# Output weights in a region of their own, four row buffers and five more PSUM banks for the first token group, last casts released by its mixers

## The chip, the cores and the metric

The kernel runs on all eight cores of one Trainium2 chip. Each core computes one of eight batch items by itself; nothing is exchanged. A time is the device time in microseconds (us) of the slowest core, from one execution. A core has a tensor engine (PE; PEld are its weight loads), a vector engine (DVE), a scalar engine (ACT), a GpSimd engine (POOL), and SP, which here issues nearly all plain DMAs. Every engine runs its instructions in the order in which they stand; a DMA issued by SP, ACT or POOL is executed by the core's 16 DMA engines, and whoever needs its data waits on a semaphore. PE's results go to eight PSUM banks of 128 x 512 float32.

## What is computed

One layer of an encoder block, S = 4096 tokens of D = 1024 per core, bf16 matmuls with float32 sums:

```python
h = rms_norm(x, g_mix);  u = h @ w_in + b_in            # GLU pair | q | k | v
v = a * sigmoid(gate);   y = conv31(v) + b_dw            # depthwise over tokens, 512 channels
y_conv = silu(layer_norm(y))
y_attn = windowed_gqa(rope(q), rope(k), v, sink)         # blocks of 128 against 3 neighbours
x += concat(y_conv, y_attn) @ w_out + b_out
x += memory_cross_attention(rms_norm(x), rms_norm(mem))  # 4 heads, 256 memory rows
x += (silu(h2 @ w_gate) * (h2 @ w_up)) @ w_down          # h2 = rms_norm(x), D_FF = 2816
out = rms_norm(x, g_final)
```

## The kernel before

The program is recorded once as a list of operations with what they read and write, and then ordered by `arrange`, a list scheduler with a cost table: it fixes the order of every engine's instructions and, from the dependences, the waits. No order is decided on the chip.

**Phase A** (tiles of 128 tokens, 32 tiles and two of `mem`): load x through five buffers `xt` (`load_x`), normalise, transpose, project with `w_in`; rotary on q and k. Results go to scratch tensors in DRAM: `s_v` (the GLU output), `s_q`, `s_k`, `s_vv` per group of four tiles. `load_vw` reads windows of `s_v` back for the convolution, six loads of 7 x 128 rows; `prefetch(0)` reads q, k, v of the first group back. Both reads stand on SP's queue, between the x loads.

**Casts.** Weights arrive as float32. 27 DMAs on POOL's queue (`next_cast`) write bf16 copies to DRAM: 8 of `s_mem`, 2 of `s_out`, 11 of `s_gu`, 6 of `s_wd`. Thirteen are released in phase A, three in the convolution, two after the memory weights, and the last nine (numbers 18 to 26) one by one by the first nine `up` matmul groups of the first FFN. Each is issued when the operation recorded last before it is done (`after=[sc.ops[-1]]`), and from number 3 on also when cast k-3 has landed.

**Convolution.** Matmuls (line 774) with band matrices that `build_t` makes; DVE adds the bias (782) and two DMAs for each quarter of the channels write `s_y`: `y0` (6 blocks, 294 KB) and `y1` (36 blocks, 1764 KB). The quarter's buffer is `yq`; the row buffers `yt` of the first group lie in it, so `y_load` waits for `y1` of the last quarter.

**Memory weights.** `mem_steps` folds the memory projections: WK (line 858), VW (16 matmul groups of two, evacuated in turn by DVE, line 887, and ACT, 885), all through one PSUM bank, number 4. Its last step, `ld_wo`, loads the output weights WO (2 MB, `s_out`) into the region that the memory weights' ring had.

**Groups.** Eight groups of 512 tokens. `p_chains(g)` is a group's mixer: LayerNorm and silu of the convolution (`ln_stat`, `ln_z`, `ln_tr`, `ln_silu`; `y_load` of row tiles of `s_y` through two buffers `yt`; the reciprocal root is a POOL `pow`), attention (`scores`, `smax`, `exps`, `ptr`, `pv`), `out_proj`, memory attention (`mem_chain`), and the norm for the FFN. `f_steps(g)` is its FFN: 22 units of gate and up, then the down projection (line 1430), weights through a ring of four 1 MB slots (`ring_load`). In the order, the FFN of group g runs with the mixer of group g+1 between its matmuls. The mixer of group 0 has no FFN beside it. It works with three PSUM banks (5, 6, 7); banks 0 to 3 are the FFN's, and bank 4 joins when the groups begin.

## Time and profile before

| | us |
|---|---|
| three runs | 2136.15, 2026.98, 2015.66; median 2026.98 |
| the profiled execution | 2019.87, the slowest core's span 2018.6 |
| spans of the eight cores | 1975.7 to 2018.6 |
| PE busy | 1854.5 of 2018.6 (92%) |
| DVE, ACT, POOL busy | 1110.2, 872.1, 122.4 |

Of the 40 slices of the page, PE is at 9 tenths or more in nearly all from the 13th on; the ones before hold the losses:

```profile
PE   3969998975775999999999999999999999999997
PEclk7989998977897999999999999999999999999999
DMA  8999864677079415331622353163316324521532
```

A slice is 50.5 us and a digit is tenths (9 is 90% or more). PEclk is the tensor engine's granted clock. Phase A takes slices 1 to 7, the convolution the next one and a half, the memory weights and group 0's mixer end in the 12th.

### The profile page before, as it was taken

Reading aid. Unit: us, or ns where it says so; the run is one execution under the profiler, and the core shown is the slowest. Engines: PE = TensorE matmul, PEld = TensorE weight load, DVE = VectorE, ACT = ScalarE, POOL = GpSimd, SP = SyncE. Lnnn points to the kernel's source line nnn. Section 1 sums busy time; section 2 is a strip of 40 time slices with the busy share of each in tenths; the row PEclk is TensorE's granted clock in tenths of the full one; section 3 lists DMA queues with packets and bytes.
Section 4 is the critical chain, followed back from the end, with each engine's and each line's share of the span. In section 5 each row is a group of like instructions: output and inputs, shape, how many; then the busy total and the mean of one; then the engine's idle time right before and its main releaser. Section 6 shows DMA issues by size and latency. Waiting matters only on the chain.

```text
span 2018.6 us, 34398 instructions; the slowest of 8 cores (1975.7 to 2018.6 us)
## 1 busy us (share of the span) xinstructions
PE 1854.5 (92%) x11516; PEld 970.1 (48%) x11516; DVE 1110.2 (55%) x2430; ACT 872.1 (43%) x1761; POOL 122.4 (6%) x206
## 2 busy tenths in 40 slices
PE   3969998975775999999999999999999999999997
PEld 2535556842332544454454455445544544544443
DVE  4746665755353545754764485457547644754432
ACT  4534543543532453544455344535444553545210
POOL 2100000001001000000000000000000000000000
PEclk7989998977897999999999999999999999999999
DMA  8999864677079415331622353163316324521532
GB/s 246 185 205 196 203 157 153 150 202 227 0 128 151 142 48 200 133 120 58 230 105 82 124 205 118 50 213 131 108 58 230 105 80 131 178 100 58 188 141 100
DMA packets 80934, 284.71 MB, mean 141 GB/s; under 512 B 7159, under 2 KB 38777, under 8 KB 62872
## 3 DMA queue, kind: packets, MB, share of 16 engines
q1 hardware_dynamic: 73592, 237.74, 36.4%
q0 software_dynamic: 2560, 27.99, 9.8%
q10 hardware_dynamic: 4608, 16.78, 2.0%
q8 instruction: 95, 1.56, 0.3%
q14 instruction: 79, 0.65, 0.1%
HBM read 273.16 MB, written 65.10 MB: 168 GB/s over the span
## 4 chain that ended last, share of the span: by engine, by line
PE 76%; DMA 9%; issue 5%; DVE 5%; ACT 2%; SPq 1%; DVEq 0%; ACTq 0%; POOL 0%; POOLq 0%
PE bank L365 51%; PE bank L1430 15%; PE bank L373 5%; PE bank L774 2%; DMA arena<-s_y 2%; PE bank L1071 2%; SPq L355 1%; DMA arena<-w_in 1%; DMA arena<-s_gu 1%; DMA arena<-s_out 1%; ACT arena L386 1%; PE bank L1075 1%; DMA arena<-x 1%; DMA s_q<-arena 1%; PE bank L508 1%
## 5 line engine op out<-in xcount | busy, mean ns | idle before, releaser
L365 PE MATMUL bank<-arena 128*128 128x512 bf16 (+1 forms) x5724 | 1287.5, 377 | 23.4 <-ACT arena L1289 4.9
L365 PEld LDWEIGHTS bank<-arena 128*128 128x128 bf16 x5724 | 555.3, 99 | 629.8 <-issue 62.2
L1430 PE MATMUL bank<-arena 128*128 128x512 bf16 x1408 | 323.2, 379 | 0.6 <-DVE arena L1441 0.6
L386 ACT ACTIVATE arena<-arena 128x1024 bf16<-128x1024 f32 x130 | 137.2, 1056 | 309.8 <-DVE arena L1441 148.6
L1105 ACT ACTIVATE arena<-bank,asm 128x384 bf16<-128x384 f32 (+1 forms) x256 | 146.6, 573 | 157.4 <-DVE asm L1093 120.0
L1430 PEld LDWEIGHTS bank<-arena 128*128 128x128 bf16 x1408 | 133.7, 98 | 149.7 <-issue 7.5
L1396 ACT ACTIVATE arena<-bank 128x512 f32<-128x512 f32 x176 | 105.1, 597 | 214.1 <-PE bank L365 211.0
L373 PE MATMUL bank<-ident,arena 128*128 128x128 bf16 x2080 | 157.4, 224 | 39.1 <-DVE arena L632 15.3
L373 PEld LDWEIGHTS bank<-ident,arena 128*128 128x128 bf16 x2080 | 136.8, 100 | 85.4 <-issue 52.3
L1089 DVE TENSOR_REDUCE asm<-bank 128x1 f32<-128x384 f32 (+1 forms) x256 | 139.7, 546 | 57.2 <-PE bank L1075 49.8
L392 POOL TENSOR_TENSOR stat<-stat,mhalf 128x1 f32<-128x1 f32 x130 | 79.2, 610 | 1390.3 <-DVE stat L390 1354.9
L1401 DVE SCALAR_TENSOR_TENSOR arena<-arena,bank 128x512 f32<-128x512 f32 x176 | 119.6, 683 | 78.3 <-ACT arena L1396 77.7
L1196 DVE TENSOR_TENSOR arena<-bank,arena 128x512 f32<-128x512 f32 x128 | 88.3, 690 | 119.4 <-PE bank L365 117.8
L396 ACT ACTIVATE arena<-arena,stat 128x1024 bf16<-128x1024 f32 x98 | 112.4, 1147 | 88.4 <-POOL stat L392 88.0
L1407 DVE SCALAR_TENSOR_TENSOR arena<-arena,bank 128x512 bf16<-128x512 f32 x176 | 120.1, 685 | 38.3 <-PE bank L365 36.0
L1071 PE MATMUL bank<-arena 128*128 128x384 bf16 (+1 forms) x256 | 82.2, 333 | 48.3 <-ACT arena L1105 15.9
L1135 ACT COPY arena<-bank 128x1024 bf16<-128x1024 bf16 x94 | 90.2, 1019 | 51.2 <-PE bank L373 51.1
L1441 DVE TENSOR_TENSOR arena<-bank,arena 128x512 f32<-128x512 f32 x64 | 39.8, 684 | 120.5 <-PE bank L1430 120.5
L1125 DVE TENSOR_SCALAR arena<-arena,asm 128x384 bf16<-128x384 bf16 (+1 forms) x256 | 80.6, 315 | 12.1 <-DVE arena L1125 0.5
L1264 DVE TENSOR_REDUCE msm<-bank 128x2 f32<-128x512 f32 x64 | 44.3, 692 | 64.6 <-PE bank L365 64.4
L1272 ACT ACTIVATE arena<-bank,msm 128x256 bf16<-128x256 f32 x128 | 60.7, 474 | 29.9 <-DVE msm L1267 20.3
L1309 DVE TENSOR_TENSOR arena<-bank,vecs_sb 128x1024 bf16<-128x1024 bf16 x32 | 39.1, 1222 | 60.0 <-PE bank L373 60.0
(85 smaller groups left out, 1286.2 us busy)
## 6 DMA issues: line engine op xcount, KB each, us to landing
arena<-s_gu SPq DMA_DIRECT2D x88, 1024.0 KB, 6.0
arena<-x SPq DMA_DIRECT2D x64, 512.0 KB, 8.2
arena<-s_wd SPq DMA_DIRECT2D x32, 1024.0 KB, 4.9
out<-arena ACTq DMA_DIRECT2D x32, 512.0 KB, 3.7
arena<-s_wd SPq DMA_DIRECT2D x16, 768.0 KB, 4.6
s_gu<-w_gate_up POOLq DMA_DIRECT2D x11, 1024.0 KB, 10.2
s_mem<-w_memory POOLq DMA_DIRECT2D x8, 1024.0 KB, 13.6
arena<-s_mem SPq DMA_DIRECT2D x8, 1024.0 KB, 7.8
```

The costliest lines, as they stand in the source:

```text
L365: ins = nc.tensor.matmul(out_ap, l, r, start=(k == 0), stop=(k == n - 1))
L373: ins = nc.tensor.transpose(o, i_, ident[:])
L386: sc.op("act", lambda: nc.scalar.activation(junk, src, AF.Square, accum_out=st[:, 0:1]), reads=[srcb], writes=[junkb, stb], cost=1.26)
L396: sc.op("act", lambda: nc.scalar.activation(dst, src, AF.Copy, scale=st[:, 2:3]), reads=[srcb, stb], writes=[dstb], cost=1.16)
L1071: ins = nc.tensor.matmul(bk[:, w0:w1], qT[:, pp, t * P:(t + 1) * P], kz[:, h2, t * P + w0:t * P + w1], start=True, stop=False)
L1089: sc.op("dve", lambda bk=bk, h2=h2: nc.vector.tensor_reduce(a[:, 0, 2 * pp + h2:2 * pp + h2 + 1], bk[:, w0:w1], mybir.AxisListType.X, ALU. ...
L1105: sc.op("act", lambda bk=bk, hh=hh: nc.scalar.activation(Pt[:, hh, w0:w1], bk[:, w0:w1], AF.Exp, bias=a[:, 1, hh:hh + 1], scale=0.125, acc ...
L1135: sc.op("act", lambda: nc.scalar.copy(PTt[k], pst), reads=[bkb], writes=[PTt_b[k]], cost=1.02)
L1396: sc.op("act", lambda: nc.scalar.activation(ta, bk[:], AF.Tanh, scale=0.5), reads=[bkb], writes=[tb])
L1401: sc.op("dve", lambda: nc.vector.scalar_tensor_tensor(ta, ta, 1.0, bk[:], ALU.add, ALU.mult), reads=[bkb], writes=[tb])
L1407: sc.op("dve", lambda: nc.vector.scalar_tensor_tensor(actT[:, c, :], ta, 0.5, bk[:], ALU.mult, ALU.mult), reads=[bkb, tb], writes=[actT_b[c]])
L1430: sc.op("pe", lambda t=t, bk=bk: nc.tensor.matmul(bk[:], actT[:, c, t * P:(t + 1) * P], w3[:, c - c0, :], start=(c == 0), stop=(c == NFC - ...
```

## The change

- **WO** gets a region of its own (40 to 56 KB of the arena) and is loaded when `y0` of the last quarter has landed; the ring's first loads wait for it and for the row tiles.
- **Row buffers.** `yt` moves out of `yq`, and group 0 has four of them (`ybuf`; the two extra ones are silu scratch).
- **Banks.** VW's matmuls use banks 0 to 3 in turn; from attention tile 2 of group 0 its mixer has all eight.
- **Group 0's memory attention** has buffers of its own (`hTm0`, `Pm0`, `PmT0`, inside the FFN's activations, which move), and no longer waits in the recorded order for all attention.
- **Casts.** The last nine are released in group 0's mixer: four by `out_proj`, four by `s_mm`, one by `p_tr`; from number 18 on none waits for cast k-3. The last step of `mem_steps` is no longer the WO load.
- **Scheduler.** SP's issue costs 0.32, DMAs are slower where both queues are busy, and a new `slack` holds back the reads of `s_v` (14 for five, 2 for the last), `s_mem` (8), `s_q`, `s_k`, `s_vv` of group 0 (30) and the last `y1` (14) in its reckoning. This moves instructions on all queues.

```diff
-    ISSUE = {"sp": 0.08, "act": 0.1, "pool": 0.6}
+    ISSUE = {"sp": 0.32, "act": 0.1, "pool": 0.6}
...
                 if s.left == 0:
+                    s.ready += s.slack
                     wait[s.e].append(s)
...
-        rd = [scr_b[casts[k - 3][0]]] if k >= 3 else []
+        rd = [scr_b[casts[k - 3][0]]] if 3 <= k < 18 else []
...
-        dma("sp", vws[k][0], full, [v_tile[n] for n in range(lo, vw_last[k] + 1)] + [v_pad], [vws[k][1]], vw_sem[k])
+        dma("sp", vws[k][0], full, [v_tile[n] for n in range(lo, vw_last[k] + 1)] + [v_pad], [vws[k][1]], vw_sem[k], (), 14.0 if k < 5 else 2.0)
...
-    WO = view(121, 16, BF16, (KC, D))
-    WO_b = reg(121, 16, BF16, D)[1]
+    WO, WO_b = mk(40, 16, BF16, KC, D)
+    wosem = DmaSem(nc, "wo")
+    wo_op = dma("sp", WO.rearrange("p a n -> p (a n)"), s_out, [scr_b[("out", 0)], scr_b[("out", 1)]], [WO_b], wosem, [y0])
+    note("wo")
...
-                bk, bkb = take("mm", 4, 1)
+                bk, bkb = take("mv", 0, 4)
...
-    yt = [mk(94 + 2 * k, 2, F32, 512) for k in range(2)]
+    yt = [mk(32 + 2 * k, 2, F32, 512) for k in range(2)]
...
+    def ybuf(g, t):
+        return sil[1][t - 2] if g == 0 and t > 1 else yt[t % 2]
...
+    def pace(g):
+        if g == 0:
+            next_cast([sc.ops[-1]])
...
+                if g == 0 and t == 2:
+                    free_p.extend((banks[i], bank_b[i]) for i in range(5))
+                    free_f.clear()
...
             def a():
+                pace(g)
                 st["b"] = proj(t, WO, [WO_b], lambda k: ymixT[:, k, t * P:(t + 1) * P], ymc_b + [yma_b[t]], True)
...
             def s_mm():
+                pace(g)
                 st["s"] = proj(t, WK, WK_b, lambda k: ha[:, k, :], [hb], False)
...
-                if g == 0:
-                    next_cast([sc.ops[-1]])
...
     for j in range(NSLOT):
-        ring_load(j, [yl_last[0]])
+        ring_load(j, [wo_op, yl_last[0]])
```

What SP's queue holds in phase A, before the change, after the writes of the first group's q and k (rows are DMAs, destination and source; `arena` is the SBUF, the number is the access size):

```order
L355 DMA s_q<-arena 128x2048
L355 DMA s_k<-arena 256x1x512
L355 DMA s_v<-arena 128x512
L355 DMA arena<-s_q 128x2048
L355 DMA arena<-x 128x1024
L355 DMA s_v<-arena 128x512
L355 DMA arena<-s_v 128x7x512
L355 DMA arena<-x 128x1024 x3
```

The same stretch of the changed kernel:

```order
L359 DMA s_q<-arena 128x2048
L359 DMA s_k<-arena 256x1x512
L359 DMA s_v<-arena 128x512
L359 DMA arena<-s_mem 128x4096
L359 DMA arena<-x 128x1024
L359 DMA s_v<-arena 128x512
L359 DMA arena<-x 128x1024 x3
L359 DMA s_v<-arena 128x512
L359 DMA arena<-x 128x1024
```

The reads of `s_q` and of `s_v` have left the stretch; they stand behind four and five more x loads, at the end of the next group of tiles.

SP's queue at the end of the convolution, before the change, from the four x loads on (`s_y<-arena 98x6x128` is `y0`, `98x36x128` is `y1`):

```order
L355 DMA arena<-x 128x1024 x4
L355 DMA s_y<-arena 98x6x128
L355 DMA gfin<-g_final 128x1024
L355 DMA arena<-x 128x1024 x2
L355 DMA s_y<-arena 98x36x128
L355 DMA arena<-s_y 128x512 x2
L355 DMA arena<-x 128x1024
L355 DMA arena<-s_y 128x512 x2
L355 DMA arena<-s_gu 128x4096 x4
L355 DMA arena<-s_q 128x2048
L355 DMA arena<-s_k 128x2x768
L355 DMA arena<-s_out 128x8192
```

And in the changed kernel:

```order
L359 DMA arena<-x 128x1024 x4
L359 DMA s_y<-arena 98x6x128
L359 DMA gfin<-g_final 128x1024
L359 DMA arena<-x 128x1024 x3
L359 DMA arena<-s_out 128x8192
L359 DMA arena<-s_y 128x512 x4
L359 DMA s_y<-arena 98x36x128
L359 DMA arena<-s_q 128x2048
L359 DMA arena<-s_k 128x2x768
L359 DMA arena<-s_gu 128x4096 x4
L359 DMA arena<-x 128x1024
```

WO and the four row tiles stand ahead of the last `y1` and of the FFN's first 4 MB, where WO stood behind both.

POOL's queue from the casts of the convolution on, before (`bnst` is the `pow` of a LayerNorm, `stat` that of an RMS norm):

```order
L355 DMA s_gu<-w_gate_up 32x16384 x4
L1009 TENSOR_TENSOR bnst<-bnst,mhalf 128x1 x4
L355 DMA s_gu<-w_gate_up 32x16384
L1009 TENSOR_TENSOR bnst<-bnst,mhalf 128x1 x2
L392 TENSOR_TENSOR stat<-stat,mhalf 128x1
L355 DMA s_gu<-w_gate_up 32x16384
L392 TENSOR_TENSOR stat<-stat,mhalf 128x1
L1009 TENSOR_TENSOR bnst<-bnst,mhalf 128x1 x2
L392 TENSOR_TENSOR stat<-stat,mhalf 128x1 x6
L355 DMA s_gu<-w_gate_up 32x16384 x3
L355 DMA s_wd<-w_down 128x4096
```

And in the changed kernel:

```order
L359 DMA s_gu<-w_gate_up 32x16384 x6
L1021 TENSOR_TENSOR bnst<-bnst,mhalf 128x1 x4
L359 DMA s_gu<-w_gate_up 32x16384 x3
L396 TENSOR_TENSOR stat<-stat,mhalf 128x1 x2
L1021 TENSOR_TENSOR bnst<-bnst,mhalf 128x1 x2
L359 DMA s_wd<-w_down 128x4096
L359 DMA s_wd<-w_down 128x3072
L359 DMA s_wd<-w_down 128x4096
L1021 TENSOR_TENSOR bnst<-bnst,mhalf 128x1
L396 TENSOR_TENSOR stat<-stat,mhalf 128x1
L359 DMA s_wd<-w_down 128x4096
```

Casts 16 and 17 now stand ahead of group 0's four LayerNorm `pow`s, and the last nine between the `pow`s of its mixer, where they stood behind them.

## Rows read from the trace of the kernel before

**Rows 1.** Spans and granted clock of the cores, two of eight.
```profile
core 0: 1975.7 us, clock 0.968
...
core 3: 2018.6 us, clock 0.959
```

**Rows 2.** Stretches of core 3 (start:end, length, then busy time).
```profile
core 3: us, PE busy (x) PEld busy (x) DVE busy (x) ACT busy (x) POOL busy (x), PEclk, DMA share, GB/s
...
100.00:150.00 50.00, 34.69 (x198) 18.24 (x196) 21.09 (x48) 14.72 (x27) 3.30 (x6) 0.85 0.92 205
...
417.00:485.00 68.00, 35.85 (x200) 18.63 (x198) 35.22 (x85) 27.78 (x57) 2.20 (x4) 0.70 0.79 236
485.00:562.00 77.00, 59.15 (x307) 27.36 (x308) 33.22 (x79) 35.37 (x68) 7.96 (x14) 0.90 0.18 39
562.00:650.00 88.00, 57.08 (x276) 26.30 (x275) 39.45 (x95) 23.00 (x51) 7.81 (x14) 0.81 0.89 147
```

**Rows 3.** Timeline of SP's queue in phase A: start, us held, what.
```profile
86.47 0.39 SPq L355 DMA_DIRECT2D s_q<-arena  x1
...
105.00 0.32 SPq L355 DMA_DIRECT2D arena<-s_q  x1
...
121.06 0.38 SPq L355 DMA_DIRECT2D arena<-s_v  x1
121.58 2.51 SPq L355 DMA_DIRECT2D arena<-x  x3
```

**Rows 4.** Timeline of PE in phase A; in brackets the idle before, and its releaser.
```profile
126.46 0.69 PE L373 MATMUL bank<-ident,arena 128*128 128x128 bf16 x5 [5.81 <-DVE arena L632]
...
146.01 0.69 PE L373 MATMUL bank<-ident,arena 128*128 128x128 bf16 x5 [9.50 <-DVE arena L632]
```

**Rows 5.** Timeline of SP's queue around the end of the convolution.
```profile
416.77 7.45 SPq L355 DMA_DIRECT2D arena<-x  x4
424.32 0.41 SPq L355 DMA_DIRECT2D s_y<-arena  x1
...
433.16 0.34 SPq L355 DMA_DIRECT2D s_y<-arena  x1
443.85 0.80 SPq L355 DMA_DIRECT2D arena<-s_y  x2
...
461.94 0.33 SPq L355 DMA_DIRECT2D arena<-s_out  x1
```

**Rows 6.** Timeline of PE ahead of the first output projection.
```profile
479.69 0.48 PE L1071 MATMUL bank<-arena 128*128 128x384 bf16 x1 [5.77 <-DMA arena<-s_k]
...
485.36 0.58 PE L365 MATMUL bank<-bout_pad,ones_pad 128*128 128x512 bf16 x1 [4.98 <-DMA arena<-s_out]
```

**Rows 7.** Groups by line of DVE, 416 to 485: evacuations of VW.
```profile
L887 DVE CAST arena<-bank 128x512 bf16<-128x512 f32 x8 | 5.5, 686 | 0.9 <-PE bank L365 0.8
```

**Rows 8.** Chain of work that ended last, four pieces: start, us, what.
```profile
562.53 6.43 PE bank L365 x24
...
751.19 6.04 PE bank L1430 x28
...
771.66 13.18 PE bank L1430 x61
...
936.41 6.04 PE bank L1430 x28
```

**Rows 9.** Timeline of POOL in the first FFN, a pair of casts.
```profile
615.83 1.04 POOL L355 DMA_DIRECT2D s_wd<-w_down  x2 [18.87 <-DMA arena<-s_gu]
```

**Rows 10.** Timeline of DVE in the first FFN.
```profile
617.57 0.55 DVE L1018 TENSOR_SCALAR arena<-arena,bnst 128x512 bf16<-128x512 f32 x1 [14.82 <-POOL bnst L1009]
...
635.27 0.69 DVE L1006 BATCH_NORM_STATS2 bnst<-arena 128x6 f32<-128x512 f32 x1 [15.03 <-DMA arena<-s_y]
```

**Rows 11.** DMA issues: count, KB each, median us to landing.
```profile
s_gu<-w_gate_up POOLq DMA_DIRECT2D x11, 1024.0 KB, 10.2
...
s_wd<-w_down POOLq DMA_DIRECT2D x4, 1024.0 KB, 20.2
```

More of the change, by code:

```diff
@@ L45 @@
 class Op:
-    __slots__ = ("e", "idx", "fn", "deps", "dma", "me", "waits", "signal", "cost", "nbytes", "n", "ready", "left", "succ", "start")
+    __slots__ = ("e", "idx", "fn", "deps", "dma", "me", "waits", "signal", "cost", "nbytes", "n", "slack", "ready", "left", "succ", "start")
 class Sched:
@@ L61, in __init__, with op @@
         self.sems = {e: nc.alloc_semaphore("prog_" + e) for e in self.ENG}
-    def op(self, e, fn, reads=(), writes=(), dma=None, cost=None, nbytes=0, after=(), touch=()):
+    def op(self, e, fn, reads=(), writes=(), dma=None, cost=None, nbytes=0, after=(), touch=(), slack=0.0):
         xr = [b for b in reads if b.excl and b not in writes]
@@ L81, in op @@
         o.nbytes = nbytes
+        o.slack = slack
         if dma is not None:
@@ L124, in arrange @@
                 q = "pool" if e == "pool" else "hw"
-                rate = 235e3 if q == "pool" else 330e3
-                queue[q] = max(queue[q], t + o.cost) + o.nbytes / rate
-                end = queue[q] + 2.0
+                t0 = max(queue[q], t + o.cost)
+                busy = queue["hw" if q == "pool" else "pool"] > t0
+                rate = (150e3 if busy else 235e3) if q == "pool" else (180e3 if busy else 300e3)
+                queue[q] = t0 + o.nbytes / rate
+                end = queue[q] + 3.0
             for s in o.succ:
@@ L347, in give_p, with dma @@
         free_p.append((bk, bkb))
-    def dma(e, out, in_, reads, writes, sem, after=()):
+    def dma(e, out, in_, reads, writes, sem, after=(), slack=0.0):
         eng = {"sp": nc.sync, "act": nc.scalar, "pool": nc.gpsimd}[e]
@@ L354, in dma @@
         n *= 2 if in_.dtype == BF16 else 4
-        return sc.op(e, lambda: eng.dma_start(out=out, in_=in_), reads=reads, writes=writes, dma=sem, nbytes=n, after=after)
+        return sc.op(e, lambda: eng.dma_start(out=out, in_=in_), reads=reads, writes=writes, dma=sem, nbytes=n, after=after, slack=slack)
     def pe_cost(k, n):
@@ L699, in mload @@
         ap, b_ = mring[k]
-        dma("sp", ap, s_mem[u], [scr_b[("mem", u)]], [b_], mring_sem[k])
+        dma("sp", ap, s_mem[u], [scr_b[("mem", u)]], [b_], mring_sem[k], (), 8.0 if u < 2 else 0.0)
     def mem_kv(k, bank):
@@ L890, in vw_ @@
             return f
-        def ld_wo():
-            wosem = DmaSem(nc, "wo")
-            dma("sp", WO.rearrange("p a n -> p (a n)"), s_out, [scr_b[("out", 0)], scr_b[("out", 1)]], [WO_b], wosem)
-            note("wo")
         for u in range(2):
@@ L916, in build_program @@
         next_cast([sc.ops[-1]])
-    actT = view(32, 22, BF16, (NFC, T))
-    actT_b = [fresh(32 + c, 1) for c in range(NFC)]
-    xres = [[mk((105, 54)[s_] + 4 * t, 4, F32, D) for t in range(4)] for s_ in range(2)]
+    actT_at = [(92 if c < 6 else 115) + c for c in range(NFC)]
+    actT = [view(o_, 1, BF16, (T,)) for o_ in actT_at]
+    actT_b = [fresh(o_, 1) for o_ in actT_at]
+    m0_atoms = [actT_b[6 + c].atoms[0] for c in range(12)]
+    xres = [[mk((105, 56)[s_] + 4 * t, 4, F32, D) for t in range(4)] for s_ in range(2)]
     xres_sem = [[DmaSem(nc, "xr%d_%d" % (s_, t)) for t in range(4)] for s_ in range(2)]
     out_sem = [[DmaSem(nc, "os%d_%d" % (s_, t)) for t in range(4)] for s_ in range(2)]
-    hTf = view(70, 8, BF16, (KC, T))
-    hTf_b = [fresh(70, 8) for _ in range(4)]
+    hTf = view(72, 8, BF16, (KC, T))
+    hTf_b = [fresh(72, 8) for _ in range(4)]
     ymixT = view(169, 8, BF16, (KC, T))
@@ L1019, in f @@
                       reads=[yb, bb], writes=[zb], cost=0.55)
-                if t + 2 < 4:
+                if t + 2 < 4 and g > 0:
                     y_load(g, t + 2)
@@ L1284, in p_tr @@
             def p_tr():
+                if t == 0:
+                    pace(g)
                 bk, bkb = bank_p()
@@ L1473, in build_program @@
     for j in range(NSLOT):
-        ring_load(j, [yl_last[0]])
+        ring_load(j, [wo_op, yl_last[0]])
     run([], [pre(1)])
-    free_p.append((banks[4], bank_b[4]))
+    assert len(free_p) == 8
+    free_p.sort(key=lambda z: [z[1] is q_ for q_ in bank_b].index(True))
+    free_f.extend(free_p[:4])
+    del free_p[:4]
     for g in range(NG):
```

44 lines of the change are left out of this document (23 added, 21 removed).

## The prediction

> **What bounds the kernel now.** I read the spans of the cores first. Core 3 is the slowest, 2018.6 us, core 0 needs 1975.7 [rows 1], so 43 us lie between cores that run the same program: something outside the program's arithmetic, such as transfers, holds some of them longer. The page shows PE at 9 tenths or more from about 650 us to the end. Two pieces of the chain of waits that answer to each other in the first and second FFN start at 751.19 and 936.41 [rows 8], so a group costs 185.2 us there; the change alters none of the work of groups 1 to 7, and I leave them as they are. What can be won lies ahead of 650. The table of stretches and the timelines of PE, SP, POOL and DVE show four places on core 3.
>
> (a) Phase A, 100 to 150: PE is busy 34.7 of 50 us at a mean clock of 0.85 [rows 2]. It idles 5.81 and 9.50 us for tiles not yet rotated, which wait for x [rows 4]. SP's queue says why: it issued the write of `s_q` at 86.47 and stood until 105.00 before it could read it back; the read of `s_v` at 121.06 stood so again, and three x loads came only at 121.58 [rows 3], though their buffers were free. The reads are for much later; the x loads behind them are not.
>
> (b) Convolution's end to the first output projection, 417 to 485: PE busy 35.9 of 68 us, clock 0.70, DVE busy 35.2 [rows 2], so neither is the bound. `y0` of the last quarter goes out at 424.32, `y1` at 433.16, and only at 443.85, when `y1` has been read out of the buffer, may the first row tiles be loaded [rows 5]. WO is issued at 461.94 [rows 5], behind 4 MB for the FFN, and PE waits for it until 485.36, and before that 5.77 us for keys that stood in the same queue [rows 6].
>
> (c) Group 0's mixer, 485 to 562: PE busy 59.2 of 77 us, clock 0.90, DMA share 0.18 [rows 2]. Nothing is saturated; a few tiles in three banks go through a long chain of engines.
>
> (d) First FFN: PE busy 57.1 of 88 us in 562 to 650, clock 0.81, DMA share 0.89 [rows 2]. From the start of its matmuls at 562.53 to the piece at 751.19 are 188.7 us. In the second FFN, from the first one's end (771.66 + 13.18 = 784.8) to 936.41, it is 151.6 [rows 8]. So 37.1 us are lost. The nine casts do it twice over. A cast recorded right after a ring load waits for that load to land, 18.87 us for one pair [rows 9], and the LayerNorm `pow`s stand behind it on POOL, so DVE waits 14.82 us for one and the attention behind it on DVE waits too; and the row tiles come late through the filled DMA engines, 15.03 us for one [rows 10].
>
> **The change, part by part.** All on core 3, against its span.
>
> *Phase A.* SP's order changes as shown: the write of `s_v` is followed by `s_mem` and x, and by three x loads, before any read of `s_q` or `s_v`. The x load that stood behind `s_q` can go some 7 us earlier, the three that went at 121.58 some 15 or more; each is hidden then by the tiles before it. What goes away at most is 5.81 + 9.50 = 15.3 us, and the half-speed matmuls after each. Those I estimate from the stretch: 34.7 us of busy time in 50 at a mean of 0.85 leave some 4 us of it to the lower of the two clock levels (1.2 GHz). Bounds: 19 and, since the DMA engines are at 0.92 there and the same bytes remain, 5. The moved reads then stand behind later x loads, where the buffers are full. I take **16**.
>
> *Convolution's end.* VW in four banks: 16 groups no longer take turns in one bank. DVE's eight evacuations are 5.5 us [rows 7], ACT has the other eight, so VW is done about 8 us behind the convolution; it lay between the attention's steps until 462. Then attention of tiles 2 and 3, LayerNorm and silu. The row tiles no longer wait for `y1`, only for `y0`: that lands at about 433, since x loads stand ahead of it as before. Behind it come WO (2 MB) and four tiles (1 MB), with three x loads ahead. At the 236 GB/s of the stretch [rows 2], 4.5 MB are 19 us: tiles at 452, 35 us behind the convolution. From there LayerNorm, transposes and silu as in the trace take some 17 to 20 us. That is 52 to 55 where 68 stand; WO has landed ahead of the tiles and costs nothing more. Bounds: DVE's busy time, 35, a gain of 33; and 68, a gain of nothing, if cast 16 takes half of the DMA engines. Cast 17 now waits on POOL for cast 16 with the four `pow`s behind it: cast 16 goes at about 426 and takes 10.2 us at the median and 20.2 in traffic [rows 11], so it has landed by 446, before the tiles; this wait hides behind theirs. I take **14**.
>
> *Mixer.* Same instructions, eight banks, buffers of its own, attention tile 3's tail beside the first projections. PE's idle time there is 77 - 59.2 = 17.8 us, the upper bound; the chain through norm, softmax and two projections keeps its length, so most of the idle stays unless tiles overlap more, and the lower bound is 0. Nearer to the chain than to PE's work: **8**. The x tile of group 0 that now stands behind the ring's 4 MB and the last `y1` may be 3 us late for its residual; that is in it.
>
> *Casts.* Numbers 18 to 26 start with the first output projection. Nine at 10.2 us [rows 11] are 92 us if they follow one another, the mixer is 69 (77 - 8) long, and in the old trace the DMA engines are nearly idle there. So two or three run on into the first 23 us of the FFN, whose four ring slots are then full and whose next load is small traffic. No `pow` stands behind a ring load any more. If all of (d) goes, that is 37; if a third of its stalls comes back, 25. I take **30**. Were the mixer's DMA idle time not there, the casts would cost what they cost now.
>
> The Trainium skill puts a price on such a cast (page "DMA: Bandwidth & Descriptors", section "Anatomy of one DMA"): 2.0 us and the bytes over 436 GB/s, an estimate of 4.4 us for 1 MB, so nine in 40 us and nothing left over in the FFN, a gain of 37 for the 30. The 10.2 us of the rows decide, since they were measured here with eight cores at work.
>
> Sum: 16 + 14 + 8 + 30 = 68. The profiled execution took 2019.87, 7 below the median of the three runs (2026.98) and 4 above the best (2015.66). 2019.9 - 68 = 1952.
>
> **Rivals.**
>
> *The traffic only moves.* WO, row tiles, 4 MB for the ring, `y1` and eleven casts are all under way at once from 417 on. For it: the share is 0.79 in that stretch already, and loads take 15 us and more in traffic [rows 10]. Against: 0.18 in the next one. Then (b) gives nothing, (c) 4, (d) 15, (a) 5: a gain of 24, 1996. The skill speaks for this rival too (same page, section "Queues, rings and completion order"): each DMA engine takes the queues with work in turn, packet by packet, so a cast and a load halve each other wherever they meet.
>
> *POOL is held by its casts, slower.* From number 18 on nothing limits how many are in flight; the old kernel held them to three. If POOL's issue stalls until an earlier one has landed, the `pow`s of the norms between them wait, and each holds up the mixer's chain. Nine casts at 10.2 us are 92 us on the chain: 1952 + 92 = 2044, within 2%; from 12 us each on (108 us) it is slower by 2%, and at the 20.2 of traffic [rows 11] it is 1952 + 182 = 2134. Against it: the pair at 615.83 was issued in 1.04 us [rows 9], with no stall.
>
> *The slowest core changes.* Core 0 has little of (a) to win. If another core keeps stalls of 15 us in other places, the gain is 50: 1970. This is inside the forecast.
>
> *Nothing of it counts* because one long DMA takes the place of each wait: 2010 to 2020.
>
> **How the numbers follow.** Two per cent is about what a measurement of this kernel can tell from no change: 40 us, so faster is below about 1980. The forecast (a gain above 40) 0.80; traffic only moves 0.11; nothing counts 0.05; POOL held 0.04, half of it beyond +2%. Faster 0.81, the same 0.17, slower 0.02. With all upper bounds, 19 + 33 + 18 + 37 = 107, it would be 1913, with all lower ones, 5 + 0 + 0 + 25 = 30, 1990. All at one end is unlikely above; below, the first rival reaches 1996. Range 1922 to 1996.
>
> **What would show it.** (a) No idle of PE above 2 us between 100 and 150; the convolution begins nearer 320 than 337. (b) Row tiles issued within 20 us of the convolution's end, VW done within 10, the first output projection 50 to 57 us after it and released by DVE, not by a DMA. (c) Casts 18 to 26 issued inside the mixer, none holding POOL for more than 1 us, DMA share above 0.7 there, and the stretch to the first gate near 69. (d) From the first gate to the first large piece of line 1430, 152 to 160 us, with DVE's waits for `pow` gone. The forecast is wrong if the projection still starts 65 us or more behind the convolution, if POOL's waits sit ahead of `pow`s in the mixer, or if the second group's period is no longer 185 us.

## The result and the profile after

The changed kernel takes 2016.77 us (median of 21 runs), the kernel before 2024.9 beside it: a ratio of 0.9967 with a 95% interval of 0.9953 to 0.9981. That is a gain of a third of a per cent where 68 us, 3.4%, were forecast, and outside the range of 1922 to 1996. (Some runs of every kernel are disturbed and longer; the ratios leave these out, so what follows goes by ratios.)

In the profiled execution the slowest core is now core 2, not core 3. The spans by core, of the changed kernel, answer to [rows 1]:

```profile
core 2: 2008.0 us, clock 0.952
core 3: 2004.3 us, clock 0.956
...
core 6: 1985.2 us, clock 0.961
```

Of the page's 40 slices: the PE's hollow in slices 9 to 13 (7, 5, 7, 7, 5 before) is now shorter and deeper (6, 3, 3, 8 in slices 9 to 12), and the DMA engines are at 8, 9, 7 and 6 tenths in these:

```profile
PE   4989998863389999999999999999999999999997
...
PEclk7999998766699999999999999999999999999999
DMA  8898865789763316322622363163326223431542
```

The stretches of core 2 of the changed kernel, which answer to [rows 2] (us; busy time of PE, PEld, DVE, ACT, POOL with the number of instructions; then the granted clock, the DMA share and GB/s):

```profile
100.00:150.00 50.00, 44.05 (x283) 24.55 (x281) 27.48 (x62) 19.44 (x37) 3.87 (x7) 0.96 1.00 199
323.00:415.00 92.00, 84.22 (x1192) 77.92 (x1193) 57.14 (x102) 40.08 (x81) 1.47 (x3) 0.71 0.59 128
415.00:479.00 64.00, 22.40 (x136) 13.02 (x133) 31.72 (x78) 22.64 (x48) 3.63 (x6) 0.63 0.94 201
479.00:588.00 109.00, 61.10 (x329) 29.30 (x330) 35.42 (x85) 36.32 (x70) 11.51 (x21) 0.80 0.86 130
588.00:650.00 62.00, 61.73 (x349) 30.57 (x348) 43.85 (x102) 30.02 (x64) 2.71 (x5) 0.96 0.34 120
```

The last line is what was wanted: behind 588 the PE is busy 61.73 of 62 us. The line above it is what it cost: the mixer of group 0 lasts 109 us instead of 77, with 61.1 us of PE work in it as before and the DMA share at 0.86 where it was 0.18.

To see it on all cores I cut each core's trace at five marks: the first and last convolution matmul, the first output projection, the end of the fourth write of the FFN's input (the mixer's end), and the first matmul of the first down projection. From there to the last matmul of the last down projection all kernels here take 1297 to 1300 us (e8_nosched 1304). Means over the eight cores of each kernel's profiled execution, us ("its end to first projection" is what lies between the convolution and the mixer; the fifth column runs from the mixer's end to the first down matmul):

| kernel | convolution starts | convolution | its end to first projection | mixer | first FFN | sum of the four |
|---|---|---|---|---|---|---|
| before | 329.0 | 78.3 | 67.8 | 75.3 | 142.2 | 363.6 |
| changed | 325.7 | 86.4 | 63.1 | 104.8 | 108.9 | 363.2 |
| e1_x0 | 326.6 | 86.1 | 63.1 | 107.3 | 109.3 | 365.8 |
| e2_casts | 326.9 | 87.2 | 62.2 | 69.2 | 132.6 | 351.2 |
| e3_sched | 327.7 | 86.2 | 57.9 | 84.3 | 136.5 | 364.9 |
| e4_small | 326.4 | 86.0 | 62.3 | 69.6 | 109.3 | 327.2 |
| e5_pe | 330.2 | 91.0 | 62.3 | 69.4 | 155.6 | 378.3 |
| e6_tiles | 327.9 | 87.3 | 38.2 | 86.6 | 134.8 | 346.9 |
| e7_split | 328.9 | 89.4 | 63.1 | 79.1 | 130.6 | 362.2 |
| e8_nosched | 330.9 | 78.1 | 73.6 | 100.8 | 109.0 | 361.5 |
| e9_both | 329.4 | 90.7 | 38.1 | 87.9 | 134.5 | 351.2 |
| e10_spread | 327.2 | 85.4 | 38.9 | 97.6 | 112.7 | 334.6 |
| e11_packets | 330.2 | 96.4 | 66.3 | 94.6 | 109.0 | 366.3 |
| e12_ring | 326.6 | 88.5 | 38.1 | 83.3 | 109.6 | 319.5 |
| e13_old_mix | 329.9 | 77.7 | 75.5 | 97.4 | 109.9 | 360.5 |

So of the changed kernel: 33 us won in the first FFN, 29.5 lost in the mixer; 4.7 won behind the convolution and 8.1 lost in it; 3.3 won in phase A.

Where the mixer's 29.5 went: PE's waits of core 2 from 412 to 700 (who waited, for whom, us in total, times, longest):

```profile
PE bank L377 <- DVE arena L1211: 27.2, 1, 27.2
PE bank L377 <- DVE arena L1030: 26.3, 1, 26.3
PE bank L377 <- DVE arena L1298: 9.4, 4, 8.4
```

The first is a norm's transpose that waits for the residual (line 1211). DVE's own timeline says what that waited for, and that DVE waited for row tiles (line 1018) ahead of it and behind it:

```profile
461.98 1.36 DVE L1018 BATCH_NORM_STATS2 bnst<-arena 128x6 f32<-128x512 f32 x2 [15.49 <-DMA arena<-s_y]
...
521.42 1.49 DVE L1211 TENSOR_TENSOR arena<-bank,arena 128x512 f32<-128x512 f32 x2 [27.14 <-DMA arena<-x]
...
542.00 0.69 DVE L1018 BATCH_NORM_STATS2 bnst<-arena 128x6 f32<-128x512 f32 x1 [12.28 <-DMA arena<-s_y]
```

And SP's queue, core 2 (start, time to the last of the group):

```profile
428.27 0.33 SPq L359 DMA_DIRECT2D arena<-s_out  x1
428.64 2.64 SPq L359 DMA_DIRECT2D arena<-s_y  x4
431.34 0.49 SPq L359 DMA_DIRECT2D s_y<-arena  x1
443.46 23.64 SPq L359 DMA_DIRECT2D arena<-s_q  x1
467.15 0.58 SPq L359 DMA_DIRECT2D arena<-s_k  x1
467.93 6.97 SPq L359 DMA_DIRECT2D arena<-s_gu  x4
475.00 1.53 SPq L359 DMA_DIRECT2D arena<-x  x1
```

The row tiles go out at 428.64, 14 us behind the convolution, and are in at 462: 33 us for 1 MB, behind 2 MB of WO and 1.5 MB of x. Then SP stands 23.64 us before the next group's `s_q`, whose buffer the attention still reads; the ring's 4 MB go out only when the mixer is about to begin, and x tile 0 of group 0 behind them. It lands 46 us after its issue. Two kinds of packets share the engines meanwhile (the DMA view of core 2, 415 to 560: packets, MB, share of 16 engines; then issues with the median us to landing):

```profile
q0 software_dynamic: 708, 8.30, 48.8%
q1 hardware_dynamic: 7727, 15.90, 41.9%
...
s_gu<-w_gate_up POOLq DMA_DIRECT2D x5, 1024.0 KB, 16.8
arena<-s_gu SPq DMA_DIRECT2D x4, 1024.0 KB, 40.6
...
arena<-s_y SPq DMA_DIRECT2D x8, 256.0 KB, 33.1
```

q0 are the casts. Their packets take 0.488 x 145 = 70.8 us of all 16 engines for 8.30 MB, 8.5 us for each MB written; the plain traffic takes 60.8 us for 15.9 MB, 3.8 us per MB. One cast packet lasts 70.8 x 16 / 708 = 1.6 us on the mean, a plain one 0.13. These are the packets' own times in company, and no fixed price: they overlap a little (the share of core 3 from 100 to 150 is 1.02). The mixer of the kernel before held two casts, numbers 16 and 17, in a stretch where hardly anything waited for a load (core 3, 484 to 515):

```profile
q0 software_dynamic: 96, 2.10, 34.5%
...
s_gu<-w_gate_up POOLq DMA_DIRECT2D x2, 1024.0 KB, 8.6
```

There a MB took 0.345 x 31 / 2.10 = 5.1 us of the engines, and a cast landed in 8.6 us at the median.

### The profile page after: what moved, and what is told of

Read it like the earlier page. It is cut to its first block, busy times and chain, and to the rows that moved or that the text cites. A ratio compares the mean times of both kernels' runs of the same rounds, so it can differ in the third digit from the quotient of the medians.

```text
span 2008.0 us, 34383 instructions; the slowest of 8 cores (1985.2 to 2008.0 us)
## 1 busy us (share of the span) xinstructions
PE 1846.9 (92%) x11516; PEld 974.5 (49%) x11516; DVE 1109.5 (55%) x2430; ACT 873.2 (43%) x1761; POOL 120.6 (6%) x206
## 4 chain that ended last, share of the span: by engine, by line
PE 78%; DMA 7%; DVE 5%; issue 5%; SPq 3%; ACT 2%; DVEq 0%; ACTq 0%; POOL 0%; POOLq 0%
PE bank L369 52%; PE bank L1447 15%; PE bank L377 5%; DMA arena<-s_y 3%; SPq L359 3%; PE bank L778 2%; PE bank L1086 2%; DMA s_v<-arena 1%; DMA arena<-w_in 1%; PE bank L512 1%; ACT arena L390 1%; PE bank L1090 1%; DVE arena L1368 1%; DVE arena L1056 1%; DVE arena L1211 0%
## 5 line engine op out<-in xcount | busy, mean ns | idle before, releaser
L369 PE MATMUL bank<-arena 128*128 128x512 bf16 (+1 forms) x5724 | 1274.7, 375 | 13.3 <-DVE stat L394 6.6
L369 PEld LDWEIGHTS bank<-arena 128*128 128x128 bf16 x5724 | 555.1, 98 | 616.0 <-issue 38.8
L1150 ACT COPY arena<-bank 128x1024 bf16<-128x1024 bf16 x94 | 90.2, 1018 | 50.9 <-PE bank L377 50.8
L1289 ACT ACTIVATE arena<-bank,msm 128x256 bf16<-128x256 f32 x128 | 60.8, 475 | 27.1 <-DVE msm L1284 17.9
```

Source lines behind the costliest of these rows:

```text
L369: ins = nc.tensor.matmul(out_ap, l, r, start=(k == 0), stop=(k == n - 1))
L1150: sc.op("act", lambda: nc.scalar.copy(PTt[k], pst), reads=[bkb], writes=[PTt_b[k]], cost=1.02)
```

## The experiments

Two theories at first. "Order": the mixer's 27 us are the price of one tile's place in SP's queue. "Traffic": the DMA engines are the bound from 415 to 560, and the casts made them so. Ratios are against the kernel before on the same chip.

**e1_x0: the late x tile goes out early.**

```diff
-    xres = [[mk((105, 56)[s_] + 4 * t, 4, F32, D) for t in range(4)] for s_ in range(2)]
+    xres = [[mk((105, 56)[s_] + 4 * (t if s_ else 3 - t), 4, F32, D) for t in range(4)] for s_ in range(2)]
```

> The changed kernel with one edit: the four x tiles of group 0 lie in the opposite order in their 16 KB region, so that it is tile 3 and no longer tile 0 that overlaps the buffer which the last y1 is written out of. Tile 0 is then loaded ahead of the row tiles, tile 3 behind the ring's 4 MB. Theory 'order': the 27.2 us that the PE lost in the changed kernel before its first norm transpose are the price of one x tile's place in SP's queue. The wait goes, the mixer of group 0 is 20 to 27 us shorter, what is late next is a row tile of group 1 or x tile 3 (some 5 us), and the kernel takes 1990 to 1997 beside 2017. Theory 'traffic': the DMA engines are full from 415 to 560 (share 0.94), so the same bytes end at the same time and another load holds the mixer; less than 5 us come back, 2012 or more.

Ratio 0.9951 (0.9934 to 0.9969), 3 us below the changed kernel with intervals that overlap, and the mixer is no shorter (107.3). The wait for x is gone; a row tile of group 1 took its place, as SP's and DVE's rows of core 4 show:

```profile
486.66 1.25 SPq L359 DMA_DIRECT2D arena<-s_y  x2
...
540.67 0.69 DVE L1018 BATCH_NORM_STATS2 bnst<-arena 128x6 f32<-128x512 f32 x1 [37.24 <-DMA arena<-s_y]
```

That tile of 256 KB was 54 us under way. "Order" alone falls: early loads of x only leave the next late load to be waited for.

**e2_casts: the last nine casts back in the first FFN,** with their limit of three; all else as changed.

```diff
     def pace(g):
-        if g == 0:
-            next_cast([sc.ops[-1]])
+        return
...
+                if g == 0:
+                    next_cast([sc.ops[-1]])
```

> The changed kernel with the last nine casts where the old kernel had them: released by the first nine up matmul groups of the first FFN, with the limit of three in flight. All else is as in the changed kernel. Theory 'traffic': without nine casts in the mixer its loads land 10 us and more earlier, the mixer is 15 to 30 us shorter, and the first FFN takes the 20 to 30 us back that its stalls cost; the sum is within 10 us of the changed kernel. Theory 'order': the x tile stands behind the last y1 and 4 MB for the ring whatever the casts do, so at least 18 of the 27 us stay in the mixer, the FFN loses its 20 to 30 again, and the kernel is slower than the changed one by 15 or more, 2032 and up.

Ratio 0.9876 (0.9838 to 0.9914), faster than the changed kernel by 0.9%. The mixer takes 69.2 us on the mean, 68.7 to 69.7 on every core, though x tile 0 still stands behind `y1` and the 4 MB. The FFN takes 132.6. So moving these casts, the term I valued at a gain of 30, costs 12 in the changed kernel (351.2 against 363.2 in the table).

**e4_small: the casts at the changed kernel's place with an eighth of their bytes.** The loads that need them read another block of the same size.

```diff
+        if k >= 18:
+            w = src.shape[-1] // 8
+            dst, src = dst[:, 0:w], src[:, 0:w]
```

> The changed kernel with casts 18 to 26 cut to an eighth of their columns; the ring loads that need them read another block of the same size instead, so the output is wrong and every other instruction, wait and transfer is the same. It gives the whole price of these nine casts' traffic at their new place. Theory 'traffic': 15 to 30 us of the mixer come back, 1987 to 2002. Theory 'order': less than 8 us come back, 2009 or more, and the wait for the x tile stays above 18 us.

Ratio 0.9755 (0.9719 to 0.9791). Mixer 69.6, FFN 109.3; core 7's stretches:

```profile
480.00:550.00 70.00, 56.74 (x318) 27.10 (x316) 34.89 (x81) 36.58 (x68) 11.68 (x21) 0.93 0.39 102
550.00:600.00 50.00, 48.73 (x269) 23.95 (x270) 37.76 (x91) 24.48 (x55) 2.71 (x5) 0.93 0.30 106
```

The nine casts' traffic costs 35 us in the mixer (104.8 against 69.6), or 23 in the FFN (132.6 in e2_casts against 109.3); "traffic" had put the first at 15 to 30.

**e13_old_mix: the kernel before, with only the casts moved.** `pace` is the changed kernel's, called at its three places.

```diff
-        rd = [scr_b[casts[k - 3][0]]] if k >= 3 else []
+        rd = [scr_b[casts[k - 3][0]]] if 3 <= k < 18 else []
...
             def s_mm():
+                pace(g)
...
-                if g == 0:
-                    next_cast([sc.ops[-1]])
```

> The kernel before with the casts' part of the change alone: the last nine released in group 0's mixer as in the changed kernel, none of 18 to 26 waiting for the third before it. My forecast's step (d) said that this is worth 30 us, because the mixer's engines were idle (share 0.18). Theory 'a full share each' (a cast takes all 16 engines for its 10 us, and the loads that the mixer waits for stand beside it): the first FFN falls from 142.2 to about 109 and the mixer grows from 75.3 to 95 or more, the kernel gains 5 to 15, 2010 to 2022 beside 2027. Forecast's theory: mixer under 85, 1998 or less.

Ratio 0.997 (0.9951 to 0.9988). FFN 109.9 as expected, mixer 97.4, and the stretch ahead of it 75.5 instead of 67.8: on core 3 the first of the nine went out at 474.37, beside the load of WO, which landed 81 us behind the convolution where it was 68 before. (Casts 16 and 17 are in the mixer here as they are in the kernel before.) The ring's 4 MB had landed by 469 on core 3, 22 us ahead of the mixer, and still 22 us were lost in it on the mean. The stretch of core 3, first in this kernel and then in the kernel before:

```profile
480.00:550.00 70.00, 37.80 (x175) 16.98 (x176) 18.64 (x48) 18.96 (x35) 8.96 (x17) 0.75 0.84 121
...
480.00:550.00 70.00, 53.26 (x267) 24.11 (x265) 28.36 (x70) 28.72 (x58) 6.86 (x12) 0.86 0.26 70
```

So the move alone brings 0.3% here, 6 us and not 30.

**e5_pe: as e2_casts, but released by matmuls, never by a ring load, and with no limit.** This undoes the cause that my step (d) named, reciprocal roots standing on POOL behind casts that wait. It changes two things at once, what releases a cast and how many may be under way.

```diff
+                mm = sc.ops[-1]
                 if j == 1:
                     ring_done()
...
+                if g == 0:
+                    next_cast([mm])
```

> As e2_casts (last nine casts in the first FFN), but each is released by the up matmul itself, never by the ring load recorded after it, and none waits for the third cast before it. Mean over the cores, the first FFN took 132.6 us in e2_casts and 109.3 with small casts (e4_small). Theory 'POOL's order' (the prediction's step d: reciprocal roots stand on POOL behind casts that wait for ring loads): with those waits gone the FFN takes 112 to 120, and the kernel 1980 to 1990. Theory 'capacity' (nine casts and the FFN's own loads are more than the DMA engines move in that time): row tiles and ring loads come late whatever releases the casts, the FFN takes 128 or more, the kernel 1995 or more.

Ratio 0.9999 (0.9981 to 1.0018); the FFN grows from 132.6 to 155.6, worse than either theory. Core 1, rows of POOL, SP and DVE:

```profile
566.68 0.55 POOL L359 DMA_DIRECT2D s_gu<-w_gate_up  x1 [10.38 <-PE bank L369]
...
585.40 0.52 POOL L359 DMA_DIRECT2D s_wd<-w_down  x1 [2.87 <-PE bank L377]
```

```profile
583.10 0.98 SPq L359 DMA_DIRECT2D arena<-s_y  x2
```

```profile
626.87 0.69 DVE L1017 BATCH_NORM_STATS2 bnst<-arena 128x6 f32<-128x512 f32 x1 [39.20 <-DMA arena<-s_y]
```

Six casts went out within 19 us, the first landed at 580, so that up to five were under way; none of them held POOL, and a 256 KB tile issued among them landed 43 us later. The old limit and the old waits for ring loads had kept the casts apart; they were not pure loss. How much POOL's order cost by itself this run can't say. DVE's waits in the first FFN give a measure: on the mean over the cores of the kernel before, 26.3 us were for row tiles and 6.0 for POOL; in e2_casts 21.8 and none.

**e11_packets: the changed kernel, casts 13 to 26 cut into smaller packets.**

```diff
+        if k >= 13:
+            dst, src = [v_.rearrange("p (b c) -> b p c", c=1024) for v_ in (dst, src)]
```

> The changed kernel, but casts 13 to 26 are walked in four column blocks of 1024, so that each moves the same bytes in four times as many packets, a quarter the size. In the changed kernel's stretch 415 to 560 a cast packet took 1.53 us of an engine (52.6% of 16 engines for 800 packets) and a packet of a load 0.12 us. Theory 'turns by packet': a load that is queued beside a cast gives one cast packet the way for each of its own; with packets a quarter as long the x tile, the row tiles and the ring land sooner, the wait of 27 us falls under 15 and the mixer from 104.8 to 90 or less; 2000 or less. Theory 'bytes': the cast's traffic counts, however it is cut; mixer 100 or more, or longer because small packets move less per us, 2010 or more.

Ratio 0.9963 (0.9943 to 0.9982), no better. But the shares shifted. Core 4, 415 to 560:

```profile
q1 hardware_dynamic: 12670, 18.87, 45.3%
q0 software_dynamic: 15802, 7.18, 40.5%
...
s_gu<-w_gate_up POOLq DMA_DIRECT2D x6, 1024.0 KB, 50.5
...
arena<-s_y SPq DMA_DIRECT2D x8, 256.0 KB, 20.3
```

The packets became far smaller than meant (454 bytes on the mean). A cast costs the engines the same per MB (0.405 x 145 / 7.18 = 8.2 us), but it now takes 50.5 us to land instead of 16.8, and row tiles 20.3 instead of 33.1. The casts give way. The mixer is 10 us shorter and the convolution 10 longer, where now DVE waits for a write of `s_y` (16.3 us on core 4) that is under way beside slow casts. "Turns by packet" is right in direction; "bytes" is right in the sum.

**e3_sched and e8_nosched: the scheduler's part alone, and the change without it.**

```diff
-    ISSUE = {"sp": 0.08, "act": 0.1, "pool": 0.6}
+    ISSUE = {"sp": 0.32, "act": 0.1, "pool": 0.6}
...
+                    s.ready += s.slack
```

> The kernel before with only the scheduler's part of the change: SP's issue cost, the slower DMA rates, and the slack on the reads of s_v, s_mem, s_q, s_k and s_vv. My step (a) as predicted: on a core that lost 15 us in phase A (core 3) the convolution begins 10 to 16 us earlier, on one that lost little (core 0) nothing changes, and the slowest core ends 8 to 16 us earlier, ratio 0.992 to 0.996. The rival 'reckoning': the same order costs the fast cores what it gives the slow ones, mean start of the convolution within 4 us of before, and it is also what made the convolution's stage 84 to 91 us long where 79 stood; then the ratio is 0.998 to 1.004.

Ratio 0.9941 (0.9923 to 0.9959), no less than the whole change brings. It does so by levelling: the cores' spans are 1998.7 to 2007.4 where they were 1975.7 to 2018.6 [rows 1]. The mean over cores gains only 2 us (convolution's start 1.3 earlier) and the slowest core 11. Over all executions that the ratio counts (8 of this kernel, 12 of the one before) the distance from the fastest to the slowest core is 17 us instead of 40, and the mean over cores 2.4 us less. In 17 of the changed kernel the distance is 24 and the mean 2002.9, where these 12 have 2004.2, so much of its third of a per cent may be levelling too.

e8_nosched takes this out of the changed kernel:

```diff
-    ISSUE = {"sp": 0.32, "act": 0.1, "pool": 0.6}
+    ISSUE = {"sp": 0.08, "act": 0.1, "pool": 0.6}
...
-                    s.ready += s.slack
```

> The changed kernel without the scheduler's part (old issue cost and rates, no slack): last y1, x tile 0 of group 0 and the row tiles stand ahead of the ring's 4 MB, with WO ahead of the row tiles as in the changed kernel. The scheduler's part alone gave 0.9941 (e3_sched) and moved the mean length of the convolution from 78.3 to 86.2 and of what follows it from 67.8 to 57.9. If these 8 us are only work moved across the boundary, here the convolution takes 78 to 80 and the stretch behind it 68 to 72, and the sum stays at 146 to 150. Theory 'order' for the mixer: x tile 0 is early, so the mixer is 15 us or more shorter than 104.8. Theory 'traffic': casts and ring loads fill the engines just so, mixer 98 or more. Together with phase A's loss I expect 2015 to 2025.

Ratio 0.9969 (0.9936 to 1.0001). The convolution takes 78.1, so its 8 us more come from the new order; behind it 73.6 instead of 63.1, so at least as much was moved across the mark. The mixer is 100.8 although x tile 0 is issued ahead of the ring: "order" falls once more.

**e6_tiles and e9_both: row tiles ahead of WO and x.** Base is e2_casts.

```diff
-[xs[t][1]], xres_sem[g % 2][t])
+[xs[t][1]], xres_sem[g % 2][t], (), 60.0 if g == 1 else 12.0 if g == 0 else 0.0)
...
-[WO_b], wosem, [y0])
+[WO_b], wosem, [y0], 3.0)
```

> As e2_casts, and the scheduler holds back the x tiles of group 1 (60), of group 0 (12) and WO (3), so that the four row tiles of the convolution's output stand on SP's queue right behind the last y0, ahead of 2 MB of WO and of 3 MB of x. In e2_casts they were issued about 13 us behind the convolution's end and DVE waited 15.1 us more for them; the first output projection came 62.2 us behind the end in the mean. Theory 'queue order': the tiles land 15 us earlier and the projection follows 48 to 54 us behind the convolution, 1985 to 1992 for the kernel. Theory 'traffic': the engines are full there (share 0.94), WO now lands last and holds the projection, less than 4 us won, 1994 or more.

Ratio 0.9835 (0.981 to 0.986), 1992.42 us, between what the two theories had. The first projection comes 38 us behind the convolution, not 62: better than "queue order" had it. But the mixer takes 86.6, so 6.6 of the 24 us remain. DVE's waits of core 1 name one of the late loads that took over (row tiles have 28.5 us in three waits besides):

```profile
DVE arena L1210 <- DMA arena<-x: 18.2, 1, 18.2
```

e9_both has e1_x0's line besides:

```diff
+    xres = [[mk((105, 56)[s_] + 4 * (t if s_ else 3 - t), 4, F32, D) for t in range(4)] for s_ in range(2)]
```

> As e6_tiles and the x tiles of group 0 in the opposite order (e1_x0's edit), so that x tile 0 goes out right behind WO. In e6_tiles the first output projection came 38 us behind the convolution instead of 62, but the mixer took 86.6 instead of 69.2 and DVE waited 18.2 us for that x tile. Theory 'one late tile': the wait goes, mixer 70 to 76, kernel 1976 to 1984. Theory 'traffic': the 4 MB of the ring and the last y1, which now run beside the mixer's start, hold the row tiles of group 1 or x tile 1 just as long; mixer 82 or more, 1988 or more.

Ratio 0.9841 (0.9799 to 0.9883), mixer 87.9, so nothing came back. Again the x tile was only the nearest of several late ones: on core 5 DVE waits 34.9 us in five parts for row tiles between 420 and 700.

**e7_split, e10_spread, e12_ring: where the casts and the ring's loads have room.**

e7_split is the changed kernel with `pace` in `s_mm` alone and the other casts released as in e5_pe:

```diff
             def a():
-                pace(g)
...
-                if t == 0:
-                    pace(g)
...
+                if g == 0:
+                    next_cast([mm])
```

> As the changed kernel, but only four casts in the mixer (released by the first product of the memory attention of each tile, so behind the x tiles and the first row tiles), and five in the first FFN, released by matmuls. If what counts is where the DMA engines have room (mixer share 0.29 and FFN 0.39 without casts' traffic): mixer 72 to 80, FFN 112 to 120, sum 190 or less where e2_casts has 202 and e4_small 179; the kernel 1983 to 1990. If any cast in the mixer delays its loads by its own 10 us (four: 35 to 40 us), the mixer takes 90 or more and nothing is won against e2_casts.

Ratio 0.9912 (0.9881 to 0.9943). Mixer 79.1 (four casts in it; 69.1 to 89.1 by core), but the FFN is at 130.6 with only five casts, which were released in a burst.

e10_spread has e9_both's order of loads and e7_split's four casts in the mixer; the other five go out four units of the FFN apart (first diff). e12_ring then holds back the ring's first loads by a slack of 45 (second diff).

```diff
+                if g == 0 and c % 4 == 1:
+                    next_cast([sc.ops[-1]])
                 if j == 1:
                     ring_done()
```

> As e9_both, but four of the nine casts go out in the mixer (with the first product of each tile's memory attention), when its loads have landed and the engines are idle (share 0.02 from 500 to 545 in e6_tiles), and the other five one by one, four up groups (some 15 us) apart, so that hardly two are in flight at once. Theory 'casts in flight' (a small load behind n casts lands n times 10 us late, as the row tile that took 43.7 us behind five casts in e5_pe): mixer within 3 us of e9_both's, first FFN 109 to 118 instead of 134.8, kernel 1958 to 1968. Theory 'capacity': the FFN stays above 128, 1975 or more.

Ratio 0.9761 (0.9733 to 0.979). The FFN is at 112.7: five casts spaced cost it 3.4 us (against e4_small), where five in a burst cost 21. The mixer missed its expectation by 10 (97.6); it begins 24 us sooner behind the convolution than e7_split's and may meet more of the traffic. What was still under way beside it was the ring's 4 MB.

```diff
-[b_], ring_sem[j % NSLOT], after)
+[b_], ring_sem[j % NSLOT], after, 45.0 if j < NSLOT else 0.0)
```

> As e10_spread, and the scheduler holds the ring's first four loads (4 MB) back by 45, so that they stand behind the x tiles of both groups and the row tiles of group 1, and go out some 35 us before the first gate needs them. In e10_spread the mixer took 97.6 us where e4_small has 69.6, and DVE waited 12.0 us for x tile 0 and 13.8 for a row tile of group 1, both issued beside those 4 MB (DMA share 0.86 to 0.99 from 413 to 500). If it is these 4 MB that hold them: mixer 75 to 85, kernel 1962 to 1973. If the casts and y1 do it: mixer 92 or more, 1978 or more.

Ratio 0.9697 (0.9682 to 0.9713), 1962.39 us, 3.0% faster than the kernel before. Convolution's end to the FFN 121.4 us (changed: 167.9), FFN 109.6, all as expected; the 14 us that the ring's slack alone took off the mixer (97.6 to 83.3) show that those 4 MB were part of its price. Rows of core 1: SP, where the ring's loads now begin at 492.54, 36 us behind the first projection, then the DMA view of 415 to 560.

```profile
423.09 1.76 SPq L359 DMA_DIRECT2D arena<-s_y  x4
...
492.54 64.29 SPq L359 DMA_DIRECT2D arena<-s_gu  x6
```

```profile
q1 hardware_dynamic: 8016, 17.48, 43.2%
q0 software_dynamic: 497, 7.48, 38.6%
...
arena<-s_y SPq DMA_DIRECT2D x8, 256.0 KB, 6.1
```

Nearly the same traffic as in the changed kernel (core 2), at a share of 82% instead of 91; but a row tile lands in 6.1 us instead of 33.1. What somebody waits for is issued before what nobody needs yet. Still, the mixer is 14 us longer than with small casts (69.6); what is left there was not taken apart.

## Why the prediction was wrong, point by point

- **(d), casts: the size was right at the place, and the step that failed is the sentence that puts them into the mixer.** The FFN fell from 147.4 to 108.6 us on core 3, 38.8 for a forecast of 30 with a bound of 37. But "in the old trace the DMA engines are nearly idle there" was read as if the mixer waited for nothing from them. Nine casts are 8.9 MB: an estimate of 45 us of all engines at the 5.1 us per MB of the quiet mixer before, and of 75 at the 8.5 that they took here, in a mixer forecast at 69. And the mixer does wait for loads: the same mixer is 69.6 us with small casts and 104.8 with whole ones. The price is 35 us, and it stood nowhere in the sum. e13_old_mix, the move by itself, gains 6 us. The forecast also let the change itself move 4 MB for the ring and a 512 KB x tile into that stretch, and priced the latter at "3 us late"; it was 27.1.
- **(d), its cause.** I read the pair held for 18.87 us [rows 9] and DVE's waits [rows 10] first of all as POOL's order. That order was the smaller part: of DVE's waits, 6.0 us on the mean against 26.3 for row tiles. e5_pe removes it, and the limit with it, and the FFN gets 23 us longer. Above all the number of casts in flight held the row tiles: spaced, five of them cost 3.4 us. [Rows 10] had said so in its second row, 15.03 us for a tile, to which I had given second place.
- **(c), mixer: 8 us were right, without casts.** 69 us forecast; e2_casts and e4_small have 69.2 and 69.6. The changed kernel has 104.8 (core 3: 107.7).
- **(b), behind the convolution: 14 forecast, 4.8 on core 3, and none if the longer convolution is counted** (from its start to the first projection 148.1 before, 150.2 after). VW was done within 10 us and the row tiles were issued 15 us behind the end, as said, and DVE released the projection. The term that failed is "4.5 MB are 19 us": the tiles landed at 461 instead of 452, 47 us behind the convolution and not 35. The 236 GB/s of [rows 2] were moved at a share of 0.79; now the share is 0.94 and the stretch of core 2 moves 201, with casts 15 to 17 in it at twice the cost per MB. With that, the lower bound of 0 was the right one. That the convolution would change at all I had not considered: the new order puts some twenty more instructions of PE into it (six for the memory weights, two for scores and four for their mask, eight transposes), and the granted clock there is 0.71 where 0.82 stood in the kernel before, as its own stretch of core 2 shows (means over the cores: 0.77 and 0.84):

```profile
323.00:402.00 79.00, 75.19 (x1169) 69.63 (x1171) 55.34 (x100) 38.81 (x78) 1.61 (x3) 0.82 0.60 142
```

  e8_nosched (clock 0.85, the old number of instructions) ties both to the scheduler's part; how much each costs I have not separated.
- **(a), phase A: 16 forecast on core 3, 9.3 measured** (337.3 to 328.0), inside its bounds of 5 to 19, but 3.3 on the mean and -7.5 on core 0. Of the two idle times of 5.81 and 9.50 us one of 3.20 is left on core 3, so the mark "none above 2 us" was missed by little. (The 4 us for half-speed matmuls should read 5: 34.7 us busy at a mean of 0.85 put 30% of them, 10.4 us, at the lower level, and half of that is the loss.) I had written that the slowest core might change and had not asked what the order costs the others; e3_sched shows that the scheduler's part levels the cores.
- **The rivals.** "The traffic only moves" had the mechanism, with a chance of 0.11, and even it was too kind: it gave (c) a gain of 4, and the mixer lost 29.5. It kept half of (d) where (d) came in full. "Nothing of it counts" (0.05) had the time, 2010 to 2020, and its long DMA in the place of a wait is the 27 us for x; but (d) did count, and it was paid for elsewhere. "POOL held by its casts" did not happen: each issue took 0.49 to 0.57 us in the changed kernel, and ahead of the nine POOL had waited for their releasers, not for a cast (core 3):

```profile
478.58 0.55 POOL L359 DMA_DIRECT2D s_gu<-w_gate_up  x1 [10.78 <-DVE arena L1058]
...
488.49 0.49 POOL L359 DMA_DIRECT2D s_gu<-w_gate_up  x1 [3.39 <-PE bank L369]
```

- **Two statements of the Trainium skill.** The Trainium skill's "DMA: Bandwidth & Descriptors", section "Anatomy of one DMA", gave an estimate of 4.4 us for such a cast. The rows do not bear it out with eight cores at work: 8.6 us to landing in the quiet mixer before, 16.8 in the changed kernel, where a MB takes 8.5 us of all engines. The same page of the Trainium skill, section "Queues, rings and completion order", says that an engine takes queues in turn, a packet at a time. I had turned that into "a cast and a load halve each other". Turns by packet halve nothing where packets differ in length, and e11_packets, with small cast packets, sees the loads land sooner and the casts later. The trace agrees with the rule in e5_pe's burst, where packets went nearly one for one and the casts' had 70% of the engines (core 1, 585 to 625):

```profile
q0 software_dynamic: 380, 3.43, 70.3%
q1 hardware_dynamic: 376, 1.96, 21.9%
```

  In the changed kernel's stretch there are eleven plain packets for each of a cast (7727 and 708), so it does not show the rule.

One of my marks was badly chosen: the "first large piece of line 1430" on the chain is not the same piece in both kernels (28 and 61 matmuls before, 61 after). The first down matmul is.

## What to carry to other kernels

Idle DMA engines in a stretch are room only for transfers that land before, or are issued behind, whatever the stretch waits for; bulk casts that overlap a small awaited load cost it 20 to 50 us here. So issue in the order of need, space bulk casts so that hardly two are in flight at a time, and hold prefetches back to when they are just in time: here that turned a gain of 0.3% into 3.0% with the same bytes. When a step moves traffic, list every load in its new place with its waiter, and try each heavy part of a change alone: here a gain of 33 us in one stage and a loss of 29.5 in the next cancelled.

## What the runs showed of the hardware

- The packets of a DMA that casts float32 to bf16 in DRAM took 8.5 us of all 16 DMA engines per MB written in the changed kernel, with 3.8 us per MB for plain loads and writes beside it; in a quiet stretch of the kernel before they took 5.1; cut into packets of 454 bytes they took 8.2 (e11_packets).
- A 256 KB load landed in 6.1 us (median of eight, e12_ring) in a stretch with spaced casts, 4.3 in the kernel before (core 1, 415 to 560), 33.1 in the changed kernel, and 43 (e5_pe) and 54 (e1_x0) in single cases with several casts in flight.
- POOL issued six casts in 19 us at 0.5 to 0.6 us each, with up to five of them under way (e5_pe); no limit on how many are under way showed up to five.
